# A decoder layer on one core: three scheduling moves around the SSM branch, the gelu and the head loop of the attention

### Which function is being tuned?

```python
h = rms_norm(x, attn_norm_g)
q, k, v, u, g = split(h @ w_in)
# branch A: a diagonal complex state space model on u (512 wide), then
y = Re(C @ states(u)) + D * u
z = gelu(y); z = z * sigmoid(z @ w_glu + b_glu); yA = z @ w_ssm_up
# branch B: 8 heads
w = softmax(q1 k1) - lam * softmax(q2 k2)          # causal, two maps per head
o = rms_norm_per_head(w @ v) * subln_g * (1 - lambda_init); yB = o @ w_attn_up
x = x + (sigmoid(g_A) * yA + sigmoid(g_B) * yB) @ w_out
# behind it: a mixture of experts (top 1 of 4 groups, top 2 of 8 experts) and a gated embedding
```

### What was edited?

- The transposes that bring the state space model's output back to channels (`outputs_by_channel(0)`) move from k = 23 to k = 17, ahead of the transposes of q and k there, and write the bank `ov` in place of `tp`. `chunk_outputs(2)`, at k = 19, waits until VectorE has read that bank (`y_evac(0)`), which VectorE does right after `rotate(2)`.
- On VectorE `qk_norm(2)` and `qk_norm(3)` stand ahead of `rotate(1)` and `rotate(2)`.
- `y` keeps the order of its columns as they come (chunk by chunk); the reordering to tokens is done where `zh` and `zl` are written. Two sbuf tiles trade places.
- The argument of the gelu is one set of three instructions of 1024 columns in step 1 (before: two sets of 512, in steps 0 and 1). The sigmoid goes from the end of step 2 to near its start, the product from step 3 to step 2, the split into `zh` and `zl` from step 4 to step 3.
- The transposed outputs of a head go to `tp` in place of free columns of `sc`. Their evacuation (`oh`, `ol`) moves to the start of the next step of both engines; `scores` no longer waits for `ol`, and `weights_transposed` does.

```diff
@@ -180,11 +180,11 @@
         tm = sb("tm", [P, 4, P], stack=p1)
-        bt = sb("bt", [P, 2, 4, P], stack=p1)
-        tt = sb("tt", [P, 2, 512], stack=p1)
         u4 = sb("u4", [P, NQ, 4, NCH], stack=p1)
         uT = sb("uT", [P, NQ, CH, NCH], stack=p1)
+        bt = sb("bt", [P, 2, 4, P], stack=p1)
         rs = sb("rs", [P, 2, 512], stack=p1)
+        tt = sb("tt", [P, 2, 512], stack=p1)
         cc = sb("cc", [P, 2, ST, SH], stack=p1)
@@ -675,8 +675,6 @@
                 full(act, G)
-                if i == 1:
-                    act.wait_ge(yt_pe, 1)
                 e.activation(v[:, :, 512 * i:512 * i + 512], pj[:, G % 2, :].rearrange("p (t n) -> p t n", t=2),
@@ -716,16 +714,25 @@
-            for j in range(HEADS + 2):
-                split_hi(P_G + j + AHEAD)
+            y_tok = y[:].rearrange("p k (i m) -> p k m i", i=CH)
+            for j in range(HEADS + 3):
+                if j >= 3:
+                    act.wait_ge(ot_pe, j - 2)
+                    e.activation(oh[:, j - 3, :], tp[:, 0:S], ACT.Copy, scale=subg[:, 0:1]).then_inc(oh_done, 1)
+                if j < HEADS + 2:
+                    split_hi(P_G + j + AHEAD)
                 if j == 0:
                     ysb_evac(1)
+                if j == 2:
+
+                    act.wait_ge(gelu_in, 1)
+                    e.activation(tt[:], tt[:], ACT.Sigmoid, scale=GELU_C).then_inc(gelu_sig, 1)
+                if j in (3, HEADS):
+                    act.wait_ge(z_done, 1 if j == 3 else 2)
+                    e.activation(zh[:].rearrange("p k (m i) -> p k m i", i=CH), y_tok, ACT.Copy).then_inc(z_hi, 1)
                 if 1 <= j <= HEADS:
...
                     e.activation(wT[:], tp[:, 0:384], ACT.Copy).then_inc(wt_done, 1)
-                if j in (4, HEADS):
-                    act.wait_ge(z_done, 1 if j == 4 else 2)
-                    e.activation(zh[:], y[:], ACT.Copy).then_inc(z_hi, 1)
                 if j < HEADS:
@@ -743,14 +750,6 @@
                     ins.then_inc(o_sq, 1)
-                if j >= 2:
-                    act.wait_ge(ot_pe, j - 1)
-                    e.activation(oh[:, j - 2, :].rearrange("p (t n) -> p t n", t=T), sc[:, :, 3 * P:], ACT.Copy,
-                                 scale=subg[:, 0:1]).then_inc(oh_done, 1)
-                if j == 2:
-
-                    act.wait_ge(gelu_in, 2)
-                    e.activation(tt[:], tt[:], ACT.Sigmoid, scale=GELU_C).then_inc(gelu_sig, 1)
                 if j == HEADS:
@@ -1067,10 +1066,9 @@
                 for k in (2 * q, 2 * q + 1):
-                    rows = (tp, ov)[q][:, S * (k % 2):S * (k % 2) + S].rearrange("p (i m) -> p i m", i=CH)
                     ins = w.scalar_tensor_tensor(
-                        out=y[:, k, :].rearrange("p (m i) -> p i m", i=CH), in0=uT[:, k],
-                        scalar=col[:, C_D + k:C_D + k + 1], in1=rows, op0=ALU.mult, op1=ALU.add)
+                        out=y[:, k, :], in0=uT[:, k].rearrange("p i m -> p (i m)"), scalar=col[:, C_D + k:C_D + k + 1],
+                        in1=ov[:, S * (k % 2):S * (k % 2) + S], op0=ALU.mult, op1=ALU.add)
                 ins.then_inc(y_read, 1)
@@ -1117,41 +1115,50 @@
             weighted_b(2)
+            qk_norm(2)
             rotate(1)
-            qk_norm(2)
             split_lo(10)
...
             weighted_b(3)
+            qk_norm(3)
             rotate(2)
-            qk_norm(3)
+            y_evac(0)
             split_lo(12)
...
                 split_lo(i)
-            y_evac(0)
...
-            def gelu_argument(q):
-                dve.wait_ge(y_read, q + 1)
+            def gelu_argument():
+                dve.wait_ge(y_read, 2)
                 tt_free()
-                yq, tq = yf[:, 512 * q:512 * q + 512], tf[:, 512 * q:512 * q + 512]
-                st.do(tt_(tq, yq, yq, ALU.mult))
-                st.do(w.tensor_scalar(tq, tq, 0.044715, 1.0, ALU.mult, ALU.add))
-                tt_(tq, tq, yq, ALU.mult).then_inc(gelu_in, 1)
+                st.do(tt_(tf, yf, yf, ALU.mult))
+                st.do(w.tensor_scalar(tf, tf, 0.044715, 1.0, ALU.mult, ALU.add))
+                tt_(tf, tf, yf, ALU.mult).then_inc(gelu_in, 1)
...
-            for j in range(HEADS + 2):
+            for j in range(HEADS + 3):
+                if j >= 3:
+                    dve.wait_ge(oh_done, j - 2)
+                    dve.wait_ge(z_done, 1)
+                    w.scalar_tensor_tensor(out=ol[:, j - 3, :], in0=tp[:, 0:S], scalar=subg[:, 0:1],
+                                           in1=oh[:, j - 3, :].bitcast(F32), op0=ALU.mult, op1=ALU.subtract)\
+                        .then_inc(ol_done, 1)
+                if j == 1:
+                    y_evac(1)
                 if j == HEADS:
                     dve.wait_ge(pj_read[G_GLU % 2], read_count(G_GLU))
-                    tt_(y[:], y[:], f8[:, 0:4, :], ALU.mult).then_inc(z_done, 1)
+                    y_own = y[:].rearrange("p k (i m) -> p k i m", i=CH)
+                    tt_(y_own, y_own, f8[:, 0:4, :].rearrange("p k (m i) -> p k i m", i=CH), ALU.mult)\
+                        .then_inc(z_done, 1)
                 if j < HEADS:
@@ -1162,13 +1169,14 @@
                     w.tensor_scalar(att[:, 4:8], att[:, 0:4], -SCALE, None, ALU.mult).then_inc(max_done, 1)
-                if j == 1:
-                    y_evac(1)
-                split_lo(P_G + j + AHEAD)
-                if j in (4, HEADS):
-
-                    dve.wait_ge(z_hi, 1 if j == 4 else 2)
-                    tt_(zl[:], y[:], zh[:].bitcast(F32), ALU.subtract).then_inc(z_lo, 1)
+                if j < HEADS + 2:
+                    split_lo(P_G + j + AHEAD)
+                if j in (3, HEADS):
+
+                    dve.wait_ge(z_hi, 1 if j == 3 else 2)
+                    zlv, zhv = (t_[:].rearrange("p k (m i) -> p k m i", i=CH) for t_ in (zl, zh))
+                    tt_(zlv, y[:].rearrange("p k (i m) -> p k m i", i=CH), zhv.bitcast(F32), ALU.subtract)\
+                        .then_inc(z_lo, 1)
                 if j < HEADS:
@@ -1186,12 +1194,6 @@
                     ins.then_inc(w_done, 1)
-                if j >= 2:
-                    dve.wait_ge(oh_done, j - 1)
-                    w.scalar_tensor_tensor(out=ol[:, j - 2, :].rearrange("p (t n) -> p t n", t=T),
-                                           in0=sc[:, :, 3 * P:], scalar=subg[:, 0:1],
-                                           in1=oh[:, j - 2, :].bitcast(F32).rearrange("p (t n) -> p t n", t=T),
-                                           op0=ALU.mult, op1=ALU.subtract).then_inc(ol_done, 1)
                 if 1 <= j <= HEADS:
@@ -1199,9 +1201,9 @@
                     ins.then_inc(o_done, 1)
-                if j < 2:
-                    gelu_argument(j)
-                if j == 3:
+                if j == 1:
+                    gelu_argument()
+                if j == 2:
                     gelu_product()
@@ -1530,12 +1532,10 @@
                 pe.wait_ge(ysb_done, pair + 1)
-                if pair == 0:
-                    pe.wait_ge(qt_done, 8)
                 for i in range(CH):
...
                         q = slice(32 * i, 32 * i + 32)
-                        o = (tp, ov)[pair][32 * jj:32 * jj + 32, :].rearrange("p (k i m) -> p k i m", k=2, i=CH)[:, :, i, :]
+                        o = ov[32 * jj:32 * jj + 32, :].rearrange("p (k i m) -> p k i m", k=2, i=CH)[:, :, i, :]
                         ins = m.matmul(o, ident[:, q], ysb[pair][:, :, jj, :], start=True, stop=True,
@@ -1580,7 +1580,7 @@
                 if k == 2:
-                    pe.wait_ge(ysb_done, 1)
+                    pe.wait_ge(y_read, 1)
                 for jj in range(4):
@@ -1628,10 +1628,10 @@
                         chunk_kernels(BU_AT[k])
+                    if k == 17:
+                        outputs_by_channel(0)
                     if k in QT_AT:
                         qk_transposes(*QT_AT[k])
-                    if k == HALF_PIECES - 1:
-                        outputs_by_channel(0)
@@ -1641,8 +1641,6 @@
                     pe.wait_ge(max_done, h)
-                if h >= 3:
-                    pe.wait_ge(ol_done, h - 2)
                 for mp in range(2):
@@ -1651,8 +1649,8 @@
                 pe.wait_ge(w_done, h + 1)
-                if h == 0:
-                    pe.wait_ge(y_read, 1)
+                if h >= 2:
+                    pe.wait_ge(ol_done, h - 1)
                 for q in range(3):
@@ -1672,12 +1670,10 @@
                 pe.wait_ge(o_done, h + 1)
-                if h + 2 < HEADS:
-                    pe.wait_ge(max_done, h + 3)
-                else:
+                if h == HEADS - 1:
                     pe.wait_ge(ol_done, h)
                 for t in range(T):
-                    ins = m.transpose(sc[:, t, 3 * P:], on[:, t, :], ident[:])
+                    ins = m.transpose(tp[:, t * P:t * P + P], on[:, t, :], ident[:])
                 ins.then_inc(ot_pe, 1)
...
```

### What did one profiled run look like?

One profiled execution on the slowest core, in us unless ns is written; L12 is line 12 of the kernel. 1 busy time (PEld: TensorE's weight loads), 2 busy tenths in 40 slices (PEclk: granted clock), 3 DMA queues, 4 the chain that ended last, 5 costly groups with the idle time before them and its releaser, 6 DMA issues.

```text
span 632.4 us, 10041 instructions
## 1 busy us (share of the span) xinstructions
PE 594.7 (94%) x3559; PEld 506.2 (80%) x3559; DVE 511.3 (81%) x758; ACT 427.8 (68%) x638; POOL 38.8 (6%) x64
## 2 busy tenths in 40 slices
PE   2999999999999899987899999999999999999887
PEld 2888888889889898777788877888778877888665
DVE  4999957689887647665699989998999989999842
ACT  6569777565977733472877778777977778677541
POOL 6002212000111000020000000000000000000000
PEclk9899999999999999985999999999999999999989
DMA  9995423324444375520499998999999998999101
GB/s 241 311 331 179 136 72 130 134 67 135 135 134 134 134 244 177 181 95 37 144 325 349 371 361 315 353 360 370 338 298 360 376 373 314 323 366 373 40 0 67
DMA packets 55429, 145.13 MB, mean 229 GB/s; under 512 B 10049, under 2 KB 10658, under 8 KB 55394
## 3 DMA queue, kind: packets, MB, share of 16 engines
q1 hardware_dynamic: 55050, 144.49, 65.8%
q0 software_dynamic: 288, 0.17, 0.4%
q10 hardware_dynamic: 56, 0.01, 0.0%
HBM read 143.60 MB, written 1.05 MB: 229 GB/s over the span
## 4 chain that ended last, share of the span: by engine, by line
PE 78%; DVE 8%; ACT 7%; issue 4%; DMA 1%; SPq 1%; POOL 0%; ACTq 0%; DVEq 0%
PE pj L1425 18%; PE pj L1427 18%; PE pj L1426 18%; PE sc L1425 4%; PE sc L1427 4%; PE sc L1426 4%; DVE wlo L867 2%; ACT whi L542 2%; PE pj L1780 1%; PE sc L1571 1%; PE tp L1822 1%; PE ov L1590 1%; PE sc L1562 1%; DMA raw<-in_w_in_dram 1%; DVE al L894 1%
## 5 line engine op out<-in xcount | busy, mean ns | idle before, releaser
L867 DVE TENSOR_TENSOR wlo<-raw,whi 128x2048 fp32r<-128x2048 f32 x134 | 304.9, 2287 | 35.1 <-ACT whi L542 34.8
L542 ACT ACTIVATE whi<-raw 128x2048 fp32r<-128x2048 f32 x134 | 256.4, 1916 | 44.1 <-PE pj L1427 24.0
L1425 PE MATMUL pj<-whi,hgh 128*128 128x512 f32 x256 | 103.6, 405 | 0.0
L1427 PE MATMUL pj<-whi,hgl 128*128 128x512 f32 x256 | 101.2, 395 | 0.0
L1426 PE MATMUL pj<-wlo,hgh 128*128 128x512 f32 x256 | 101.0, 394 | 0.0
L1425 PE MATMUL pj<-whi,ah 128*128 128x512 f32 x160 | 65.2, 408 | 2.1 <-DVE al L894 2.1
L1426 PE MATMUL pj<-wlo,ah 128*128 128x512 f32 x160 | 63.8, 399 | 0.0
L1427 PE MATMUL pj<-whi,al 128*128 128x512 f32 x160 | 63.7, 398 | 0.0
L1427 PEld LDWEIGHTS pj<-whi,hgl 128*128 128x128 f32 x256 | 48.2, 188 | 11.4
L1425 PEld LDWEIGHTS pj<-whi,hgh 128*128 128x128 f32 x256 | 48.5, 189 | 10.3 <-DVE hgl L906 0.5
L1426 PEld LDWEIGHTS pj<-wlo,hgh 128*128 128x128 f32 x256 | 48.3, 189 | 10.0
(11 more groups left out here) (318 smaller groups left out, 1032.1 us busy)
## 6 DMA issues: line engine op xcount, KB each, us to landing
raw<-in_w_exp_gate_dram SPq DMA_DIRECT2D x64, 512.0 KB, 4.7
raw<-in_w_exp_up_dram SPq DMA_DIRECT2D x64, 512.0 KB, 5.9
raw<-in_w_exp_down_dram SPq DMA_DIRECT2D x64, 512.0 KB, 5.4
raw<-in_w_in_dram SPq DMA_DIRECT2D x44, 512.0 KB, 5.2
raw<-in_w_attn_up_dram SPq DMA_DIRECT2D x8, 512.0 KB, 4.3
raw<-in_w_out_dram SPq DMA_DIRECT2D x8, 512.0 KB, 4.8
raw<-in_w_ple_gate_dram SPq DMA_DIRECT2D x8, 512.0 KB, 5.5
raw<-in_w_ssm_up_dram SPq DMA_DIRECT2D x4, 512.0 KB, 4.4
```

What stands on the lines that cost most here:

```text
L542: e.activation(whi[:, i % NSPL, :], raw[:, i % NRAW, :], ACT.Copy).then_inc(hi_done, 1)
L867: w.tensor_tensor(wlo[:, i % NRAW, :], raw[:, i % NRAW, :], whi[:, i % NSPL, :].bitcast(F32), ALU.subtract).then_inc(lo_done, 1)
L1425: m.matmul(o, lh, rh, start=start, stop=False, skip_group_check=True)
L1427: return m.matmul(o, ll, rh, start=False, stop=stop, skip_group_check=True)
```

### What were the times without the change?

| what | value |
|---|---|
| time of the profiled execution | 634.39 us |
| span in its profile | 632.4 us |
| PE busy | 594.7 us (94%) |
| DVE busy | 511.3 us (81%) |
| ACT busy | 427.8 us (68%) |
| POOL busy | 38.8 us (6%) |
| granted TensorE clock, mean | 0.981 of full speed |
| PE's share of the chain that ended last | 78% |

### Did it help?

Run time went up by 1.5%.

The changed kernel took 644.84 us (median, 643.16 to 646.19) against 634.19 us for the kernel before: a ratio of 1.0153, 95% interval 1.0115 to 1.0192, 10.7 us slower. That is outside the range that was given (635.5 to 642.5 us). The profiled execution took 644.6 us with a span of 642.7 us, against 632.4 us before.

What follows compares the result with a forecast made beforehand. The prediction took TensorE to bound the touched part. It summed 634.4 + 3.6 (prologue) + 2.4 (head loop) = 640.4 us, put the likeliest time at 639.5 us for possible slack, range 635.5 to 642.5 us.

Steps and rivals of the forecast that it cites:

- Two new waits in the prologue, 1.2 and 2.4 us: Prologue: TensorE stalls about 1.2 us for late rotate(1), then about 2.4 us one quarter later, where y_evac(0) must also end.
- Together 3.6 us, straight on the path: Prologue: the two TensorE stalls add up to 3.6 us, all of it added to the kernel's time.
- The values of head 1 come about 0.9 us late: Head loop: sigmoid and its table load ahead of wT and exponentials, plus a longer gelu argument, delay these values about 0.9 us.
- A stall of 2.4 us at the transposed weights of head 2: Head loop: the product stands ahead of ol of head 0, which weights_transposed(2) needs, so some 2.4 us of stall.
- Net 2.4 us for the head loop: Head loop: stalls against 1.7 us saved, minus later costs of the new order, net some 2.4 us added, less if engines catch up.
- The waits of the scores for ol (1.7 us): Head loop: the only two TensorE waits that the change can take away, 1.7 us together.
- the wait for zl: End of the head loop: the wait for z_lo(2) stays; no size given.
- The layout of y and the shorter reads shorten VectorE: VectorE: the new layout and shorter reads cut its work, but it is not the limit; no size given.
- The strongest way to the other side: Whole kernel: prologue waits covered, only the 1.7 us of ol waits vanish, earlier gelu fills idle VectorE: 632.7 us; faster by over 1% 0.02.
- slack may swallow some of it: Head loop: slack may swallow part of its share, so the likeliest time is 639.5 us rather than the sum 640.4.

### Why was the prediction wrong?

The main cause of the 10.7 us is the order of VectorE's work in the prologue. `qk_norm(2)` and `qk_norm(3)` stand ahead of `rotate(1)` and `rotate(2)` and wait there for TensorE's transposes of the previous q or k. So the rotations start late, TensorE waits for them twice, and behind these waits it works at half clock for a while. With that half of the change alone in the kernel before, the time was 642.61 us, 8.5 us more than before; with only the norms put back behind the rotations in the changed kernel it was 636.9 us, 7.9 us less than the changed kernel. Taken against the kernel before that was timed beside each (634.19 and 634.68 us), the second figure is 8.4 us. So the two agree: 8.5 us from the prologue and 2.2 us from the head loop make the 10.7 measured.

Step by step:

- **Two new waits in the prologue, 1.2 and 2.4 us: right.** They were 1.39 and 2.17 us, with the cause that the prediction named.
- **"Together 3.6 us, straight on the path": this is the step that failed.** The waits made 3.6 us, but the prologue cost 8.5 us. The term that was missing is the clock: behind the first wait the granted clock fell from 1.00 to 0.50 and 3.3 us more were lost; behind the second, 1.7 us. The prediction counted a wait at its length, as if TensorE came back at the speed at which it had stopped. When the same waits were filled with transposes of the identity, with the outputs starting where they had started behind the waits, the clock stayed at 1.00 from 92 to 128 us and the kernel took 641.55 us, 3.3 us less (in the trace the prologue became 4.8 us shorter). The Trainium skill, page "TensorE: Matmul & The Clock Gate", section "What's actually happening", describes a gate that leaves the array at half rate when it has been idle and at full rate when it has been busy; by that rule the trace agrees (0.50 behind the idle time, 1.00 with it filled). How often it strikes can't be read from the length of a wait here: four traces have the same wait of 2.5 us in the head loop, and behind it the changed kernel kept 1.00, while the clock fell to 0.57 to 0.59 over 4 us in the other three (norms put back; that with the old layout of y; waits filled).
- **The values of head 1 come about 0.9 us late: right.** They start at 167.66 us, 9.47 us behind the kernel before, and the scores of head 0 were 8.53 us behind: 0.94 us.
- **A stall of 2.4 us at the transposed weights of head 2: right** (2.50 us).
- **Net 2.4 us for the head loop: about right in the time, not in the reasons.** The loop lost 3.1 us in the two traces, and 2.2 us of the measured time are not the prologue's. The waits of the scores for ol (1.7 us) went as forecast. The terms with a size make only 0.9 + 2.4 - 1.7 = 1.6 us; the other 0.8 us stood for what the new order costs later, without a wait that was named. The end of the loop, where the wait for zl was expected to stay, lost 1.4 us more (from 10.31 us behind the kernel before at the scores of head 5 to 11.67 us at the first matmul with zh of P_UP): the wait there fell from 1.98 to 0.51 us, but new ones of 1.48 us for ol and 1.03 us for wT stand ahead of it.
- **"The layout of y and the shorter reads shorten VectorE": wrong in sign.** y_evac became shorter (1.17 to 0.87 us), but each instruction that now does the reordering became longer: zh 1.06 to 2.04 us, zl 1.22 to 2.01, the product with the gate 1.23 to 2.06. At step 8 these three follow one another ahead of P_UP, with wT behind zh. With the norms behind the rotations and the old layout back the kernel took 635.35 us, against 636.9 with the new layout. The Trainium skill, page "SBUF — State Buffer", section "Door 1: The DMA port swizzle", says that accesses run at full rate within a line of 16 bytes and pay for each change of line. For zh and zl, y is read here with a stride of 64 f32, and for the product the gate is read with one of 4 f32, so that each element lies in another line than the one before it; the traces agree with the rule in both cases. The section also counts a stride of 4 fp32 as still free; the product, with just that stride, took 2.06 us in place of 1.23, and the measurement decides.
- **What the loop's own cost hangs on** is not the gelu's steps alone, as the prediction's account has it. With the gelu back in its old steps (and old layout, and norms behind) the kernel took 635.09 us against 635.35, and the waits for ol were still there, 5.3 us in all. They point to the bank `tp`, which now carries both the transposed outputs and the transposed weights: weights can't be transposed until ol has been read out, one step later and behind whatever stands ahead of it on ScalarE and VectorE. That is read from the waits of that run; a kernel with the gelu moved and the outputs' transposes in `sc` was not tried. Neither of these two times can be told from the kernel before (ratios of 0.9996 to 1.0036 and 0.9978 to 1.0028), although their traces show the head loop 2.0 and 2.9 us longer than its 71.45 us; why that doesn't reach the end in full stays open.
- **The strongest way to the other side** (the waits covered, 632.7 us) did not happen. The prologue's waits were not covered, and nothing of the 1.7 us was left once the waits had moved to the transposed weights.
- **Chances and range.** Within 1% was given 0.65, and what came, 1.5% slower, 0.33. The sum itself, 640.4 us, was pulled down to 639.5 on the ground that slack may swallow some of it; the traces show none up to the loop's end, and the 5.0 us of slow clock would have made the sum 645.4.

About 1.4 us come back behind the loop, at the router, where the kernel before has a slow stretch (0.62) and the profile after has not. The change did nothing there: from the transposes of x1 to the first matmul with pma it takes 16.1 to 16.2 us in three of the eight traces (the kernel before, norms put back, prologue's half alone) and 14.5 to 14.6 us in the other five.

### What carries over to other kernels?

Count a new wait of TensorE, in a stage where it is otherwise always busy, not at its length but at its length plus a possible slow stretch behind it: here 3.6 us of waits cost 8.5 us. Before an instruction is moved ahead of another on an in-order engine, look at what each of them waits for, and at which comes first in the trace; an early place for an instruction whose wait ends late only delays what stands behind it. And when a reordering of columns is taken out of one instruction, time the instructions into which it goes.

### What did the runs show of the hardware?

- A wait of 1.39 us was followed by a granted clock of 0.50 to 0.61 in three of three profiles (the changed kernel, the kernel before with only the norms moved ahead, and with the whole prologue's half), but for different lengths: 3.3 us were lost in the first, 1.7 us in each of the others. A wait of 1.33 us later in the second of them was followed by none.
- The wait of 1.98 us ahead of the first matmul with zh of P_UP, which the edits of these kernels did not touch, was followed by 1.00 in the kernel before, by a window of 4 us at 0.57 with only the norms moved ahead, and by one at 0.68 with the prologue's half.
- The time goes with the clock: executions of the changed kernel whose mean granted clock was 0.980 took 640.9 to 643.8 us, those at 0.970 or 0.971 took 647.5 to 648.1 us.
- A copy of 128x1024 on ScalarE from contiguous f32 to contiguous fp32r took 1.06 us; with the source read at a stride of 64 elements, 2.04 to 2.10 us. A tensor_tensor of 128x1024 on VectorE took 1.22 us contiguous, 1.96 to 2.01 with one source at a stride of 64 elements and 2.06 with one at a stride of 4.
- In the changed kernel the sigmoid's table load ran ahead of the wait that stands before the sigmoid (load at 163.14 us, function at 166.17 us, 1.75 us of wait between them).
